# Two 64-row gate matmuls in place of each 128-row one, and tanh on half partitions, in the recurrent part of a hybrid encoder step

### What is the reference?

```python
D_RNN, N_RNN_BLOCKS, RNN_BLOCK = 512, 8, 64

def rg_lru(x, h0, wa, ba, wx, bx, lam):
    B, T, _ = x.shape
    xb = x.reshape(B, T, N_RNN_BLOCKS, RNN_BLOCK)
    r = jax.nn.sigmoid((jnp.einsum('btni,nij->btnj', xb, wa).reshape(B, T, D_RNN) + ba))
    ig = jax.nn.sigmoid((jnp.einsum('btni,nij->btnj', xb, wx).reshape(B, T, D_RNN) + bx))
    log_a = -RG_C * r * jax.nn.softplus(-lam)
    a = jnp.exp(log_a)
    u = jnp.sqrt(-jnp.expm1(2.0 * log_a)) * (ig * x)
    u = u.at[:, 0].add(a[:, 0] * h0)
    _, hs = lax.associative_scan(_lin_combine, (a, u), axis=1)
    return hs, hs[:, -1]

# in the layer
q, k, v, rx, rg, ga, gb = jnp.split(h @ w_in[l], SPLIT_POINTS, axis=-1)
xc, cr_new = causal_dwconv(rx, cr_prev, rnn_conv_w[l], rnn_conv_b[l])
hseq, h_new = rg_lru(xc, h_prev, rnn_gate_a_w[l], rnn_gate_a_b[l],
                     rnn_gate_x_w[l], rnn_gate_x_b[l], rnn_lambda[l])
rnn = hseq * jax.nn.gelu(rg)
```

### Which lines change?

The weight tile of each gate, 128x128 with two 64x64 corners in use, is gone. A tile of 128 rows and 128 columns now holds both gates: rows 0 to 63 are the first block and rows 64 to 127 the second, and of the 128 columns 64 belong to one gate and 64 to the other, in opposite order for the two blocks. A matmul contracts 64 rows and writes 128 partitions. The first block uses rows 0 to 63 and writes bank 4, the second uses rows 64 to 127 and writes bank 5, and the two alternate. The count of matmuls stays 6 for a chunk, with as many columns as before. The two tanh become four of 64 partitions each, two of which write to the other half of the partitions than they read, and the first of them waits for both banks. The bias of the second gate is rolled by 64 partitions to fit, and the gate weights loaded, scaled and split are half as many.

```diff
@@ -142,7 +142,7 @@
         bufT, bufR = at_(37334, WC), at_(50854, WC)
         mst = at_(51207, 2 * WC, F16).rearrange("p (s t) -> p s t", s=2)
         xsp = [at_(37687, WC, F16), xsp_lo]
-        gw, gws = bufT[:, 0:2 * P], at_(51560, 4 * P, F16).rearrange("p (s n) -> p s n", s=2)
+        gw, gws = bufT[:, 0:P], at_(51560, 2 * P, F16).rearrange("p (s n) -> p s n", s=2)
         praw = [at_(37888, D), at_(38912, D)]
         fsp0 = at_(39936, 7 * 4 * 2 * P, F16).rearrange("p (c k s m) -> p c k s m", c=7, k=4, s=2)
         psum_w = at_(43520, 4 * 512).rearrange("p (c m) -> p c m", c=4)
@@ -748,7 +748,7 @@
                     else:
                         sp.wait_ge(x_gate, 2 * NS * j)
                         sp.wait_ge(x_d2, 3 * NS * j)
-                    sp.dma_start(gw, a["w_rgate"][j].rearrange("p g m -> p (g m)")).then_inc(gw_loaded, 16)
+                    sp.dma_start(gw, a["w_rgate"][j]).then_inc(gw_loaded, 16)
                 if r and kind_of(r - 1) == GATES:
                     gate_row(r - 1, 0)
                     gate_row(r - 1, 1)
@@ -1476,13 +1476,18 @@
 
             def gates(j, s):
                 n, (t0, w) = NS * j + s, chunk(s)
-                act.wait_ge(x_gate, 2 * n + 1)
+                low, high = slice(0, 64), slice(64, 128)
+                act.wait_ge(x_gate, 2 * n + 2)
                 act.wait_ge(x_conv, 3 * n + 3)
                 cols = rowA[:, t0:t0 + w]
-                act.activation(cols, ps[:, 4, 0:w], ACT.Tanh, scale=0.5 * CS, bias=half_bias(0, j)).then_inc(x_act, 1)
-                act.wait_ge(x_gate, 2 * n + 2)
+                act.activation(cols[low], ps[low, 4, 0:w], ACT.Tanh, scale=0.5 * CS, bias=half_bias(0, j)[low])
+                act.activation(cols[high], ps[high, 5, 0:w], ACT.Tanh, scale=0.5 * CS, bias=half_bias(0, j)[high])\
+                    .then_inc(x_act, 1)
                 keep_above_zero(act, x_d2, 3 * (n - 1))
-                act.activation(bufI[s % 2][:, 0:w], ps[:, 5, 0:w], ACT.Tanh, scale=0.5 * CS, bias=half_bias(1, j)).then_inc(x_act, 1)
+                act.activation(bufI[s % 2][low, 0:w], ps[high, 4, 0:w], ACT.Tanh, scale=0.5 * CS,
+                               bias=half_bias(1, j)[high])
+                act.activation(bufI[s % 2][high, 0:w], ps[low, 5, 0:w], ACT.Tanh, scale=0.5 * CS,
+                               bias=half_bias(1, j)[low]).then_inc(x_act, 1)
                 act.wait_ge(x_act, 4 * n + 1)
                 keep_above_zero(act, x_d2, 3 * n - 2)
                 act.activation(bufT[:, 0:w], cols, ACT.Tanh, scale=half_bias(2, j), bias=half_bias(2, j)).then_inc(x_act, 1)
@@ -3024,11 +3029,13 @@
                 pe.wait_ge(x_xlo, 8 * NP + n + 1)
                 pe.wait_ge(p_ev, p_evacuated(r, 0, 2))
                 keep_above_zero(pe, x_act, 4 * n - 2)
-                for g in range(2):
-                    for m, (wp, hp) in enumerate(PASSES):
-                        mm = pe.matmul(ps[:, 4 + g, 0:w], gws[:, wp, P * g:P * g + P], xsp[hp][:, 0:w],
+                for m, (wp, hp) in enumerate(PASSES):
+                    for g in range(2):
+                        own = slice(64 * g, 64 * g + 64)
+                        mm = pe.matmul(ps[:, 4 + g, 0:w], gws[own, wp, :], xsp[hp][own, 0:w],
                                        start=(m == 0), stop=(m == 2))
-                    mm.then_inc(x_gate, 1)
+                        if m == 2:
+                            mm.then_inc(x_gate, 1)
 
             GATE_SLOTS = {(0, 3): 0, (0, 5): 1, (1, 2): 2, (1, 4): 3, (1, 6): 4, (2, 2): 5}
             for r in range(NR):
@@ -3255,7 +3262,7 @@
 
 _IN = [("params", (P, NPAR)), ("rel_table", (8, 513)), ("w_mod", (16, P, KT, P)), ("w_mod_rest", (32, P, D)), ("c", (2, D)),
        ("w_v", (P, KT, 512)), ("w_proj", (2 * NR, P, KT, P)), ("cache_kT", (NJ, P, PAST)), ("cache_v", (4, P, NJ, P)),
-       ("w_rgate", (NJ, P, 2, P)), ("w_branch", (KT, P, KT, P)), ("w_out", (KT, P, KT, P)), ("w_up", (2 * NF, P, KT, P)),
+       ("w_rgate", (NJ, P, P)), ("w_branch", (KT, P, KT, P)), ("w_out", (KT, P, KT, P)), ("w_up", (2 * NF, P, KT, P)),
        ("w_down", (4 * NI, P, 4, P)), ("x_cols", (KT, P, 2, TH)), ("x_prompt", (TP, D)), ("x_sample", (TS, D))]
 _OUT = [("k_prompt", (NJ, P, PAST)), ("k_sample", (NJ, P, TS)), ("v_prompt", (4, P, NJ, P)),
         ("v_sample", (TS, NJ, P)), ("rnn_hold", (P, 32)), ("y", (KT, P, 2, TH)),
@@ -3289,7 +3296,7 @@
     c = np.concatenate([i["c_prompt"], i["c_sample"]])
     par = [cols(c), cols(i["mod_mix_b"][0]), cols(i["mod_ffn_b"][0]), cols(i["norm_mix_g"][0]),
            cols(i["norm_ffn_g"][0]), cols(i["rnn_conv_w"][0]), cols(i["rnn_conv_b"][0]), cols(i["rnn_gate_a_b"][0]),
-           cols(i["rnn_gate_x_b"][0]), cols(i["rnn_lambda"][0]), cols(i["state_rnn_h"][0, 0]),
+           np.roll(cols(i["rnn_gate_x_b"][0]), 64, axis=0), cols(i["rnn_lambda"][0]), cols(i["state_rnn_h"][0, 0]),
            cols(i["state_rnn_conv"][0, 0]), cols(i["ffn_conv_w"][0]), cols(i["ffn_conv_b"][0]),
            cols(i["state_ffn_conv"][0, 0]), cols(i["final_norm_g"])]
     xp, xs = i["x_prompt"][0], i["x_sample"][0]
@@ -3297,11 +3304,11 @@
     down = tiles(i["ffn_down_w"][0]).reshape(4, 2, P, NI, 2, P)
     x_cols = np.concatenate([xp[0:1024], xs[0:32], xp[1024:2048], xs[32:64]]).T
 
-    gate_w = np.zeros((NJ, P, 2, P), np.float32)
+    gate_w = np.zeros((NJ, P, P), np.float32)
     for g, name in enumerate(("rnn_gate_a_w", "rnn_gate_x_w")):
         for n in range(8):
-            b = 64 * (n % 2)
-            gate_w[n // 2, b:b + 64, g, b:b + 64] = i[name][0][n]
+            b, m = 64 * (n % 2), 64 * ((n + g) % 2)
+            gate_w[n // 2, b:b + 64, m:m + 64] = i[name][0][n]
     return {
         "params": np.ascontiguousarray(np.concatenate(par, axis=1)),
         "rel_table": np.ascontiguousarray(i["rel_bias_table"][0].T[:, ::-1]),
```

### Where does the old version spend its time?

One profiled execution on the slowest core, in us unless ns is written; L12 is line 12 of the kernel. 1 busy time (PEld: TensorE's weight loads), 2 busy tenths in 40 slices (PEclk: granted clock), 3 DMA queues, 4 the chain that ended last, 5 costly groups with the idle time before them and its releaser, 6 DMA issues.

```text
span 2692.3 us, 50625 instructions
## 1 busy us (share of the span) xinstructions
PE 2645.6 (98%) x18664; PEld 1771.5 (66%) x18664; DVE 1750.8 (65%) x3367; ACT 1362.9 (51%) x2666; POOL 628.2 (23%) x698
## 2 busy tenths in 40 slices
PE   7999999999999999999999999999999999999998
PEld 2466666666668888557996666666666666666665
DVE  4966464655646666776778788888888875242433
ACT  4967474755656666113556555565555653121211
POOL 2600000000008889000000254433344311101000
PEclk9999999999999999999999999999999999999999
DMA  8621322031294442556552354445545438567572
GB/s 281 200 74 66 135 78 105 25 109 71 93 231 95 112 156 105 183 210 202 143 142 69 126 181 166 171 168 189 181 159 179 165 120 325 212 233 262 210 249 106
DMA packets 238419, 423.07 MB, mean 157 GB/s; under 512 B 57816, under 2 KB 162776, under 8 KB 230056
## 3 DMA queue, kind: packets, MB, share of 16 engines
q1 hardware_dynamic: 229400, 412.03, 46.1%
q10 hardware_dynamic: 8848, 8.74, 1.0%
HBM read 283.42 MB, written 139.92 MB: 157 GB/s over the span
## 4 chain that ended last, share of the span: by engine, by line
PE 84%; DVE 5%; ACT 4%; DMA 3%; issue 2%; POOL 1%; SPq 0%; DVEq 0%; ACTq 0%; POOLq 0%
PE ps L2988 57%; PE ps L3240 14%; PE ps L3080 4%; PE ps L3067 3%; PE ps L3056 2%; DMA arena<-in_w_mod_rest 2%; PE ps L2912 1%; ACT arena L1600 1%; PE ps L3094 1%; POOL arena L1140 1%; PE ps L3029 1%; DVE arena L2393 1%; DVE arena L2471 1%; ACT arena L1607 1%; DVE arena L2089 0%
## 5 line engine op out<-in xcount | busy, mean ns | idle before, releaser
L2988 PE MATMUL ps<-arena 128*128 128x352 f16 (+1 forms) x11880 | 1613.1, 297 | 5.1 <-ACT arena L1768 2.1
L2988 PEld LDWEIGHTS ps<-arena 128*128 128x128 f16 x11880 | 1100.6, 97 | 513.1 <-ACT arena L1768 2.5
L3240 PE MATMUL ps<-arena 128*128 128x352 f16 x2772 | 414.9, 310 | 0.5 <-DVE arena L2689 0.5
L3240 PEld LDWEIGHTS ps<-arena 128*128 128x128 f16 x2772 | 264.7, 96 | 150.8 <-issue 1.0
L1197 POOL TENSOR_TENSOR arena<-arena 128x128 f32<-128x128 f32 x44 | 30.6, 695 | 740.4 <-DMA arena<-in_w_down 740.1
L3094 PE MATMUL ps<-arena 128*128 128x424 f16 (+1 forms) x960 | 172.5, 341 | 2.1 <-DVE arena L2471 1.4
L1760 ACT ACTIVATE arena<-ps 128x352 f32<-128x352 f32 x264 | 116.3, 460 | 98.8 <-PE ps L2988 98.8
L1153 POOL CAST arena<-arena 64x512 f16<-64x512 f32 x8 | 4.9, 610 | 689.6 <-DMA arena<-in_cache_kT 689.3
L3080 PE MATMUL ps<-arena 128*128 128x64 f32 (+2 forms) x1200 | 151.0, 272 | 0.5 <-DVE arena L2435 0.5
L1207 POOL TENSOR_TENSOR arena<-arena 128x176 f32<-128x176 f32 (+1 forms) x57 | 56.2, 986 | 398.4 <-DMA arena<-ffn_hidden 398.4
L3080 PEld LDWEIGHTS ps<-arena 128*128 128x128 f32 (+2 forms) x1200 | 144.4, 193 | 3.4 <-issue 2.1
(11 more groups left out here) (239 smaller groups left out, 3587.1 us busy)
## 6 DMA issues: line engine op xcount, KB each, us to landing
hidden_combinations<-arena SPq DMA_DIRECT2D x48, 616.0 KB, 3.2
arena<-hidden_combinations SPq DMA_DIRECT2D x24, 1232.0 KB, 7.8
arena<-in_w_up SPq DMA_DIRECT2D x44, 512.0 KB, 4.9
down_combinations<-arena SPq DMA_DIRECT2D x44, 448.0 KB, 2.8
ffn_hidden<-arena SPq DMA_DIRECT2D x44, 440.0 KB, 3.1
arena<-down_combinations SPq DMA_DIRECT2D x10, 1792.0 KB, 7.8
arena<-down_combinations SPq DMA_DIRECT2D x20, 896.0 KB, 6.9
arena<-ffn_hidden SPq DMA_DIRECT2D x50, 352.0 KB, 3.9
```

The lines of the kernel that those rows point to most:

```text
L2988: mm = pe.matmul(out, wt[:, k, wp, :], act_t[:, k, hp], start=(first and k == 0 and n == 0), stop=(last and k == K - 1 and n == 2), skip_g ...
L3240: mm = pe.matmul(ps[:, down_bank(n, k), 0:CF].rearrange("p (w t) -> p w t", w=2), dwt(i)[:, wi, wp, :], dact[i][:, :, bi, hp, :], start=(i ...
```

### How long did it take before?

| | before |
|---|---|
| time, median of 3 runs | 2694.43 us |
| span of the profiled execution | 2692.3 us |
| PE busy | 2645.6 us (98%) |
| ScalarE (ACT) busy | 1362.9 us (51%) |
| VectorE (DVE) busy | 1750.8 us (65%) |
| share of TensorE in the chain that ended last | 84% |
| gate matmuls (L3029) in that chain | 1% |

### What was expected?

The prediction took TensorE to bound the projections: overlap saves 0.45 us a chunk, less 0.12 for row changes and weight loads, leaving 0.33, or 7.9 us over 24 chunks; ScalarE's extra costs nothing. Forecast 2686.5 us, range 2682.5 to 2694.

### What happened to the run time?

The edit hardly moved the run time (+0.21%).

The changed kernel takes 2701.17 us, the median of 17 runs (2698.25 to 2711.96). The kernel before takes 2695.73 us in the 17 runs beside it (2689.77 to 2702.24). The ratio is 1.0021 with an interval of 1.0011 to 1.003: slower by about 0.2%, where 0.3% faster was forecast.

The account below looks back on a forecast made before the run.

Parts of the forecast that it names:

- TensorE bounds the stretch, so the time of the gate matmuls is on the path: In the projections TensorE is always busy; each chunk's 0.90 us of gate matmuls sets the end, 21.6 us over 24 chunks.
- The two row halves stream together: Neighbouring gate matmuls on different row halves and banks overlap, taking a chunk from 0.90 to 0.45 us, 10.8 us in all.
- 0.33 us a chunk left of the 0.45, 7.9 us in all: Gate matmuls: saving expected per chunk once 0.12 us is taken off the 0.45, over 24 chunks.
- both reasons: Gate matmuls: weight loads may no longer hide, and 128-to-64-row changes may empty the array; together 0.12 us a chunk, an estimate.
- ScalarE gets 1.1 us more a chunk: Gate tanh: two half-partition tanh replace each full one of 0.55 us and get no shorter, 26 us more in all.
- None of it should reach TensorE: ScalarE's extra tanh time is absorbed: about 50 us free in each 140, and a 1.33 us wait behind the gates.
- The strongest way to the other side: Gate matmuls: pairs don't stream together, row changes cost 0.15 us twice a chunk; 7 us added, about 2701.5 us; slower: 0.07.

### Why was the prediction wrong?

**What decided the result.** The change makes ScalarE take four half-partition tanh a chunk in place of two whole ones, and at two of the six places of each tile where gate matmuls are issued, those of the chunks 4 and 5, TensorE then waits for ScalarE's work. With the whole tanh put back alone, and the packed matmuls kept, the kernel took 2689.31 us (ratio to before 0.9974, interval 0.9963 to 0.9986) and TensorE had no wait in the projections. With the halved tanh alone, and the matmuls of before, it took 2704.56 us (ratio 1.003, 1.0017 to 1.0042). Both together took 2701.17 us against 2695.73 (1.0021, 1.0011 to 1.003). From the first to the last gate matmul the three traces differ from before by -5.8, +10.0 and +6.1 us. The first two add up to +4.2; the rest is about 8 x 0.25 = 2 us, an estimate: at the 8 places where TensorE has to wait, faster gate matmuls only make it wait longer. That the first tanh of a chunk now waits for both banks isn't the cause: the kernel with the whole tanh had that wait and no loss, the one with the halved tanh alone didn't have it and lost.

**TensorE bounds the stretch, so the time of the gate matmuls is on the path.** Right: with the packed matmuls and whole tanh, 5.8 us less from the first gate matmul to the last came through to the whole time (7.4 us less between the medians, 4 to 10 us by the interval).

**The two row halves stream together.** Right, and it is the overlap that gains. With all six matmuls on one half the six took 1.07 us; on two halves they take 0.62. "TensorE: Matmul & The Clock Gate" of the Trainium skill (Part 3, The mechanism) has matmuls of different row groups start about 4 ns apart, and the trace agrees with 3 to 4 ns between the two of a pair, wherever TensorE had not waited ahead of them.

**0.33 us a chunk left of the 0.45, 7.9 us in all.** The size was somewhat off: 0.25 us a chunk. The overlap gave its full 0.45 us. The two passages between 128-row and 64-row matmuls (changes of row mode) took 0.20 us of it, 0.094 ahead of the group, 0.091 behind it and some 0.01 in it, where 0.12 was put for both reasons, the passages and weight loads that no longer hide. "TensorEngine Tiling (Array Packing)" of the Trainium skill (Key Properties) says that a change of tiling mode drains TensorE. The trace agrees: no weights are loaded ahead across the change, and PEld, which never waited there before, idles for 0.29 us on each side of a group.

The two reasons weren't separated. Within a group the loads hide: a pair follows the one ahead of it after 0.15 to 0.16 us, like single matmuls before. But the 0.09 us of a passage is also about the time of one weight load, so it may be the first load behind each change that no longer hides. The prediction put a load at 0.14 us, from six in 0.84; that is the distance of their starts, which the matmuls set. A load takes 0.10 us before and 0.09 after:

```profile
L3029 PEld LDWEIGHTS ps<-arena x144: 96/97/98, 166.9 to 709.2; 128*128 128x128 f16 x144
...
L3035 PEld LDWEIGHTS ps<-arena x144: 92/94/96, 166.0 to 714.2; 64*128 64x128 f16 x144
```

**ScalarE gets 1.1 us more a chunk.** Too small: 1.37 us. The duration of a half tanh was right (0.55 us, as for a whole one), but the engine starts its next instruction 0.46 us after a whole one and 0.57 us after a half one. What counts on a full engine is the distance of the starts. "ScalarE: Activation LUTs" of the Trainium skill (What ACT_TABLE_LOAD costs) lets back-to-back ACTIVATEs overlap by about 93 ns. The trace agrees for whole ones (0.55 - 0.46 = 0.09 us) and not for those of 64 partitions, which don't overlap with what follows; there the measurement decides.

**"None of it should reach TensorE."** This is the step that failed: the extra time of ScalarE was put at nothing on the path, and TensorE waited 10.6 us for it in all (5.6 ahead of the gate matmuls of chunk 4, 1.8 ahead of those of chunk 5, 3.2 between projection matmuls or behind those of chunk 4), where it had not waited before. It was argued from the mean, 50 us free in each 140, and from one pause of 1.33 us behind the tanh of another chunk. But ScalarE isn't evenly loaded. In the second round of a tile it does the tanh of the chunks 2 and 3, four table loads of 1.28 us, its share of the projections and the high half of chunk 4 in one row, and between the tanh of chunk 2 and that high half it idled before for only 1.29 and 0.86 us, waiting for VectorE. Those two pauses are not free: they are still there after (1.28 and 0.85 us), so what VectorE has to deliver comes later too. The true slack was at the end of this chain. Before, VectorE had chunk 4 ready at 378.22 us, and TensorE came to it at 380.14: 1.92 us. Against this stand 2 x 1.37 = 2.74 us of tanh and 2 x 0.25 = 0.5 us by which TensorE comes earlier. The difference is 1.3 us; TensorE waited 1.47 us (1.71 us between the starts of the last projection matmul and the first gate matmul, less the usual 0.24). Of what is left, 0.10 us lies between the end of VectorE's instruction (381.66) and TensorE's start (381.76). With the second gate's tanh taken whole (three a chunk) the same sum gives 1.38 + 0.5 - 1.92, nothing, and the wait measured was 0.08 us.

**The wait behind the gate matmuls of chunk 4.** It was not foreseen. The next projection product needs a bank that ScalarE reads only after a table load of 1.28 us, right behind its work for chunk 4. As ScalarE had become late for the gate matmuls, it was late for this bank too: 0.70 us more in each of the 4 tiles, also in the kernel with three tanh.

**The strongest way to the other side.** The prediction gave about 2701.5 us for the case that the pairs don't stream together and each change between 128 and 64 rows costs 0.15 us. The measured 2701.17 us is near it by luck: the pairs did stream together, and a change cost 0.09 us. A late ScalarE was considered and put at nothing.

What the sum should have been, from the times between the projection matmuls on either side of a group: -4.0 us at the chunks 0 to 3 of the four tiles (16 x 0.25), +7.7 us at the chunks 4 and +1.1 us at the chunks 5, and +1.1 us of waits between projection matmuls: about +6 us.

### What carries over to other kernels?

When a change moves work from the bounding engine to another, follow that engine's instructions from the first that gets longer to the next thing that the bounding engine waits for, and take the slack there, where the result lies ready; count how many changed instructions lie in between, and how much earlier the bounding engine now arrives. A mean busy share, and pauses spent waiting for a third engine that moves along, say little. Halving the partitions of a tanh saved nothing of its time here (0.55 us for 353 columns either way), so a layout for TensorE that splits the read-out of its banks has to be charged with whole instructions.

### What did the runs show of the hardware that was not expected?

- With the three matmuls of one row half issued ahead of the three of the other (one run), a group still took 0.81 us, against 0.80 alternating, and the six started at 0, 10, 160, 170, 312 and 322 ns. The two that signal a semaphore, third and sixth as issued, started last. The second half's matmuls thus don't wait for all of the first half's. "TensorE: Matmul & The Clock Gate" of the Trainium skill (Part 3, The mechanism) has matmuls start strictly in the order of the program; this run shows otherwise for different row halves, and the measurement decides.
- A half-partition tanh (64 x 353) takes 0.55 us like a whole one, and the next instruction starts 0.57 us after it in place of 0.46. Ahead of a half one the overlap stays: a whole instruction of 0.63 us (128 x 512) is followed by a half tanh 0.53 us after its start. Whether the 64 partitions or the change from one half of the partitions to the other does this was not tried.
- A passage from 128-row to 64-row matmuls costs 0.09 us, and one back as much, with 72 full matmuls between two such groups. One weight load takes as long (0.094 us).
